# 256 instead of 272 tokens after the first mixer, token-major expert sums, and Exp(-0.5 Ln) in four norms, on one Trainium2 core

## The diff under test

Three parts, made together.

1. From the gates of the first mixer on, all steps of the first block (gates, output projections, addition to the stream, norm, feed-forward) take the columns `N_META:T1`, 256 of them, instead of all 272.
2. The expert sums lie token by token: bank `2c + half` holds 128 tokens by 512 channels. In `down` and `scatter` the activations (or the 0/1 matrix) are now the loaded operand of 128 columns, and the expert's weights (or outputs) the moving one with 512 columns, half as many matmuls. After the loop the sums are copied to SBUF, turned by 16 transposes into banks 4 to 7 and then scaled and added as before.
3. In four norms (the key norm, the group norm, and the two gated norms) ScalarE computes Ln and then Exp with scale -0.5, in place of Sqrt on ScalarE and the reciprocal on VectorE.

The diff; left out at the "..." are further lines of the feed-forward part in which only `T1` becomes `T2` or `N_META:T1` is taken:

```diff
@@ -782,12 +782,12 @@
             @block.scalar
             def _(act):
                 act.wait_ge(dve_s.sem, dve_s.value)
-                act_s.on(S.activation(grow, grow, ACT.Sqrt))
+                act.wait_ge(act_s.sem, act_s.on(S.activation(grow, grow, ACT.Ln)))
+                act_s.on(S.activation(grow, grow, ACT.Exp, scale=-0.5))
 
             @block.vector
             def _(dve):
                 dve.wait_ge(act_s.sem, act_s.value)
-                dve.wait_ge(dve_s.sem, dve_s.on(V.reciprocal(grow, grow)))
                 dve.wait_ge(dve_s.sem, dve_s.on(V.tensor_tensor(kk, kk, grow, ALU.mult)))
 
                 for j in range(CT):
@@ -1222,12 +1222,13 @@
             def _(act):
                 for j in range(CT):
                     act.wait_ge(pe_s.sem, pe0 + 8 + j + 1)
-                    act_s.on(S.activation(gnr[:, j, :], bank[j][:, 0:T1], ACT.Sqrt, bias=eps_gn, scale=1.0 / DH))
+                    act_s.on(S.activation(gnr[:, j, :], bank[j][:, 0:T1], ACT.Ln, bias=eps_gn, scale=1.0 / DH))
+                act.wait_ge(act_s.sem, act_s.value)
+                act_s.on(S.activation(gnr, gnr, ACT.Exp, scale=-0.5))
 
             @block.vector
             def _(dve):
                 dve.wait_ge(act_s.sem, act_s.value)
-                dve.wait_ge(dve_s.sem, dve_s.on(V.reciprocal(gnr, gnr)))
                 dve.wait_ge(dve_s.sem, dve_s.on(V.tensor_tensor(dev, dev, gnr, ALU.mult)))
                 for j in range(CT):
                     n = dve_s.on(V.tensor_scalar(dev[:, j, :], dev[:, j, :], param("ln_x_w", j), param("ln_x_b", j), ALU.mult, ALU.add))
@@ -1239,12 +1240,12 @@
 
         mixer_stack.close()
         over_qkv = Memory(first_kept, after_mixer, FIRST)
-        gates = over_qkv.take(2 * KD, T1)
-        part = over_qkv.take(KD, T1)
-        merged = over_qkv.take(KD, T1)
+        gates = over_qkv.take(2 * KD, T2)
+        part = over_qkv.take(KD, T2)
+        merged = over_qkv.take(KD, T2)
         s_mix = Signal(nc, ctx, "branch_b_gated")
         merge_stack = ExitStack()
-        parts = split_memory(merge_stack, "merge_", 2 * KD, T1)
+        parts = split_memory(merge_stack, "merge_", 2 * KD, T2)
         gates0, parts0 = act_s.value, dve_s.value
 
         def merge(engine, m, psum):
@@ -1259,14 +1260,14 @@
             engine.wait_ge(s_mix.sem, s_mix.on(V.tensor_tensor(merged[:, j, :], psum, gates[:, KD + j, :], ALU.mult)))
             engine.wait_ge(dve_s.sem, parts0 + j + 1)
             return V.tensor_tensor(merged[:, j, :], merged[:, j, :], part[:, j, :], ALU.add)
-        project([xnT, y_sb, y_rw], T1,
+        project([xnT[:, :, N_META:T1], y_sb[:, :, N_META:T1], y_rw[:, :, N_META:T1]], T2,
                 [(7 + m // 4, (m % 4) * P, P, 0) for m in range(2 * KD)]
                 + [(SB_OUT + i, m * P, P, 1 + i) for i in range(2) for m in range(KD)],
                 merge, 7, 6, parts, owner=lambda m: "act" if m < 2 * KD else "dve")
 
         def add_to_stream(engine, m, psum):
-            return V.tensor_tensor(hT[:, m, :], hT[:, m, :], psum, ALU.add)
-        project([merged], T1, [(W_OUT + m // 4, (m % 4) * P, P, 0) for m in range(KD)], add_to_stream, W_OUT, 2, parts,
+            return V.tensor_tensor(hT[:, m, N_META:T1], hT[:, m, N_META:T1], psum, ALU.add)
+        project([merged], T2, [(W_OUT + m // 4, (m % 4) * P, P, 0) for m in range(KD)], add_to_stream, W_OUT, 2, parts,
                 owner=lambda m: "dve")
         merge_stack.close()
 
@@ -1275,16 +1276,16 @@
         arena = ExitStack()
         take = lambda name, shape, dt: arena.enter_context(nc.sbuf_tensor(name, shape, dt))
         MODC = 512
-        fmem = Memory(take("ffn_memory", [P, 4 * T1 + 2 * MODC], F32), 0, 4 * T1 + 2 * MODC)
-        fsig = fmem.take(2, T1)
-        fprod = fmem.take(2, T1)
+        fmem = Memory(take("ffn_memory", [P, 4 * T2 + 2 * MODC], F32), 0, 4 * T2 + 2 * MODC)
+        fsig = fmem.take(2, T2)
+        fprod = fmem.take(2, T2)
         ada = fmem.take(2, MODC)
-        ffn_hi, ffn_lo = take("ffn_hidden_hi", [P, FT, T1], F32R), take("ffn_hidden_lo", [P, FT, T1], F32R)
-        fx_hi, fx_lo = take("ffn_x_hi", [P, KD, T1], F32R), take("ffn_x_lo", [P, KD, T1], F32R)
+        ffn_hi, ffn_lo = take("ffn_hidden_hi", [P, FT, T2], F32R), take("ffn_hidden_lo", [P, FT, T2], F32R)
+        fx_hi, fx_lo = take("ffn_x_hi", [P, KD, T2], F32R), take("ffn_x_lo", [P, KD, T2], F32R)
         norm_stack = ExitStack()
-        nmem = norm_stack.enter_context(nc.sbuf_tensor("ffn_norm", [P, 2, KD, T1], F32))
+        nmem = norm_stack.enter_context(nc.sbuf_tensor("ffn_norm", [P, 2, KD, T2], F32))
         hnT, fsq = nmem[:, 0], nmem[:, 1]
-        rms_norm(hT, hnT, lambda j: param("norm_ffn", j), None, T1, fsq, fsig[:, 0, :])
+        rms_norm(hT[:, :, N_META:T1], hnT, lambda j: param("norm_ffn", j), None, T2, fsq, fsig[:, 0, :])
         with nc.Block() as block:
             @block.scalar
             def _(act):
...
@@ -1389,7 +1390,7 @@
                         pe.wait_ge(s_flo.sem, k + 1)
                         for m in range(KD):
                             for w, x in ((hi, ffn_hi), (hi, ffn_lo), (lo, ffn_hi)):
-                                mm = T.matmul(bank[m][:, 0:T1], w[:, i, m * P:m * P + P], x[:, k, :],
+                                mm = T.matmul(bank[m][:, 0:T2], w[:, i, m * P:m * P + P], x[:, k, :],
                                               start=(k == 0 and w is hi and x is ffn_hi), stop=(k == FT - 1 and w is lo))
                     s_used.on(mm)
                 sum_partitions(2 * N_ADA, 7)
...
@@ -1449,9 +1450,9 @@
                     dve.wait_ge(s_sig.sem, m + 1)
                     if m >= 2:
                         dve.wait_ge(s_flo.sem, m - 1)
-                    s_hid.on(V.tensor_tensor(fprod[:, m % 2, :], bank[b][:, 0:T1], fsig[:, m % 2, :], ALU.mult))
+                    s_hid.on(V.tensor_tensor(fprod[:, m % 2, :], bank[b][:, 0:T2], fsig[:, m % 2, :], ALU.mult))
                     dve.wait_ge(s_hid.sem, 2 * m + 1)
-                    s_hid.on(V.tensor_tensor(fprod[:, m % 2, :], fprod[:, m % 2, :], bank[b + 1][:, 0:T1], ALU.mult))
+                    s_hid.on(V.tensor_tensor(fprod[:, m % 2, :], fprod[:, m % 2, :], bank[b + 1][:, 0:T2], ALU.mult))
                     rest_of(m + CUT)
                     dve.wait_ge(s_fhi.sem, m + 1)
                     s_flo.on(V.tensor_tensor(ffn_lo[:, m, :], fprod[:, m % 2, :], ffn_hi[:, m, :].bitcast(F32), ALU.subtract))
@@ -1462,7 +1463,7 @@
                 modulation(2 * N_ADA)
                 dve.wait_ge(s_ada_sum.sem, 12)
                 for m in range(KD):
-                    dve_s.on(V.tensor_tensor(hT[:, m, :], hT[:, m, :], bank[m][:, 0:T1], ALU.add))
+                    dve_s.on(V.tensor_tensor(hT[:, m, N_META:T1], hT[:, m, N_META:T1], bank[m][:, 0:T2], ALU.add))
                 c0 = ROWS1["b_ada_2"][0]
                 for cb in range(6 * D // MODC):
                     lo, n = cb * MODC // P, MODC // P
@@ -1875,15 +1876,16 @@
                     act.wait_ge(pe_s.sem, pe_s.value)
                     if per_head:
                         for q in range(2):
-                            act_s.on(S.activation(norm[:, 2 * q:2 * q + 2, :], two(bank[q]), ACT.Sqrt, bias=eps_rms, scale=1.0 / P))
+                            act_s.on(S.activation(norm[:, 2 * q:2 * q + 2, :], two(bank[q]), ACT.Ln, bias=eps_rms, scale=1.0 / P))
                     else:
-                        act_s.on(S.activation(norm[:, 0, :], bank[0][:, 0:T2], ACT.Sqrt, bias=eps_rms, scale=1.0 / C))
+                        act_s.on(S.activation(norm[:, 0, :], bank[0][:, 0:T2], ACT.Ln, bias=eps_rms, scale=1.0 / C))
+                    n = GH if per_head else 1
+                    act.wait_ge(act_s.sem, act_s.value)
+                    act_s.on(S.activation(norm[:, 0:n, :], norm[:, 0:n, :], ACT.Exp, scale=-0.5))
 
                 @block.vector
                 def _(dve):
-                    n = GH if per_head else 1
                     dve.wait_ge(act_s.sem, act_s.value)
-                    dve.wait_ge(dve_s.sem, dve_s.on(V.reciprocal(norm[:, 0:n, :], norm[:, 0:n, :])))
                     for h in range(GH):
                         dve_s.on(V.scalar_tensor_tensor(out=sq[:, h, :], in0=o[:, h, :], scalar=gain(h), in1=norm[:, h if per_head else 0, :],
                                                         op0=ALU.mult, op1=ALU.mult))
@@ -2301,13 +2303,14 @@
                     pe.wait_ge(s_lo.sem, n + 1 if e == 0 else n)
                     pe.wait_ge(s_hlo.sem, e + 1)
                     hi, lo = piece_view(w_hi[:, n % 4, :], 2), piece_view(w_lo[:, n % 4, :], 2)
-                    for d in range(KD):
-                        out_ = bank[d // 2][:, (d % 2) * T2:(d % 2) * T2 + T2]
-                        cut = slice(d * P, d * P + P)
-                        for f in range(2):
-                            for w, h in ((hi, hid_hi), (hi, hid_lo), (lo, hid_hi)):
```

(51 more changed lines are left out.)

## What the kernel has to compute

```python
h = concatenate([meta, x])                       # 16 + 256 tokens
# first block: stick-breaking attention and a recurrence along the tokens
kk = kk / maximum(norm(kk), 1e-12)               # per head of 64
y_rw = group_norm_heads(rwkv7_recurrence(...))   # (y - mean) * rsqrt(var + eps)
merged = sigmoid(gate_sb) * (y_sb @ w_sb_out) + sigmoid(gate_rw) * (y_rw @ w_rw_out)
h = h + merged @ w_out
hn = rms_norm(h, norm_ffn)
h = h + (silu(hn @ w_gate) * (hn @ w_up)) @ w_ffn_out      # hidden width 2816
x = rms_norm(h, norm_final)[16:16 + 256]
# second block: gated delta rule (norm per head) and HGRN2 (one norm over all heads)
oA = rms_norm(oA, w) * silu(gateA);  oB = rms_norm(oB, w) * silu(gateB)
x = x + g1 * (concat(oA, oB) @ w_out)
h = rms_norm(x) * (1 + sc2) + sh2
# 64 experts of width 256, 8 of them for each token, and one shared expert
x = x + g2 * (sum_e (silu(h @ Wg[e]) * (h @ Wu[e]) * gate[e]) @ Wd[e] + shared(h))
out = rms_norm(x)
```

## Baseline

| | |
|---|---|
| median of 3 runs | 1966.33 us |
| profiled execution, its time | 1966.13 us |
| its span | 1964.4 us |
| mean granted TensorE clock | 0.894 |
| TensorE matmul busy | 1602.8 us (82%) |
| VectorE busy | 1077.5 us (55%) |
| ScalarE busy | 657.1 us (33%) |
| HBM read | 328.38 MB, 168 GB/s over the span |

### Profiler output for the unedited kernel

One profiled execution on the slowest core, in us unless ns is written; L12 is line 12 of the kernel. 1 busy time (PEld: TensorE's weight loads), 2 busy tenths in 40 slices (PEclk: granted clock), 3 DMA queues, 4 the chain that ended last, 5 costly groups with the idle time before them and its releaser, 6 DMA issues. The chain is left out here.

```text
span 1964.4 us, 28877 instructions
## 1 busy us (share of the span) xinstructions
PE 1602.8 (82%) x11742; PEld 1398.6 (71%) x11742; DVE 1077.5 (55%) x1528; ACT 657.1 (33%) x871; POOL 127.2 (6%) x246
## 2 busy tenths in 40 slices
PE   2995487698688869599553578999999999999997
PEld 1995386598688868399553468777777777777774
DVE  1546661546677653475538556555555555555553
ACT  1333220243433222345113233333334444434341
POOL 5000000000011110000003100000000000000000
PEclk9997685699899879699887778999999999999998
DMA  4340000044477756164000028877778888888881
GB/s 166 129 153 0 1 3 1 1 172 156 156 257 257 246 186 135 43 122 137 1 0 0 1 70 265 281 281 271 271 274 296 293 298 296 295 295 291 301 296 48
DMA packets 217891, 331.42 MB, mean 169 GB/s; under 512 B 8321, under 2 KB 165200, under 8 KB 217760
## 3 DMA queue, kind: packets, MB, share of 16 engines
q1 hardware_dynamic: 206880, 292.68, 43.9%
q0 software_dynamic: 10544, 35.79, 5.5%
q10 hardware_dynamic: 336, 1.11, 0.2%
HBM read 328.38 MB, written 1.18 MB: 168 GB/s over the span
## 5 line engine op out<-in xcount | busy, mean ns | idle before, releaser
L2579 DVE TENSOR_TENSOR weights_lo<-raw_weights,weights_hi 128x2048 fp32r<-128x2048 f32 x99 | 225.4, 2291 | 82.4 <-ACT weights_hi L2487 82.4
L2487 ACT ACTIVATE weights_hi<-raw_weights 128x2048 fp32r<-128x2048 f32 x99 | 187.6, 1918 | 19.1 <-DMA raw_weights<-in_w_gate 19.1
L2294 PE MATMUL bank<-x_hi,weights_hi 128*128 128x256 f32 x544 | 157.8, 290 | 20.4 <-DVE weights_lo L2579 17.7
L506 PE MATMUL bank<-in_x_hi,in_w_hi 128*128 128x256 f32 (+2 forms) x472 | 139.4, 295 | 26.0 <-DVE in_w_lo L483 26.0
L2295 PE MATMUL bank<-x_lo,weights_hi 128*128 128x256 f32 x544 | 156.3, 287 | 0.0
L2296 PE MATMUL bank<-x_hi,weights_lo 128*128 128x256 f32 x544 | 156.2, 287 | 0.0
L506 PE MATMUL bank<-in_x_hi,in_w_lo 128*128 128x256 f32 (+2 forms) x472 | 137.7, 292 | 0.0
L506 PE MATMUL bank<-in_x_lo,in_w_hi 128*128 128x256 f32 (+2 forms) x472 | 137.6, 291 | 0.0
L2294 PEld LDWEIGHTS bank<-x_hi,weights_hi 128*128 128x128 f32 x544 | 106.9, 196 | 24.0 <-DVE weights_lo L2579 23.2
L1379 PE MATMUL bank<-ffn_x_hi,ffn_weights_hi 128*128 128x272 f32 x352 | 108.4, 308 | 15.3 <-DVE ffn_weights_lo L1425 15.3
L2374 PE MATMUL bank<-raw_weights,gathered_pair 128*64 128x512 f32 x512 | 113.4, 595 | 0.0
(11 more groups left out here) (547 smaller groups left out, 4179.0 us busy)
## 6 DMA issues: line engine op xcount, KB each, us to landing
raw_weights<-in_w_gate SPq DMA_DIRECT2D x64, 1024.0 KB, 9.2
raw_weights<-in_w_up SPq DMA_DIRECT2D x64, 1024.0 KB, 10.0
raw_weights<-in_w_down SPq DMA_DIRECT2D x64, 1024.0 KB, 6.8
weight_ring<-in_w_in SPq DMA_DIRECT2D x18, 2048.0 KB, 9.5
modulation_weights<-in_w_ada POOLq DMA_DIRECT2D x48, 512.0 KB, 5.8
weight_ring<-in_w_ffn_in SPq DMA_DIRECT2D x22, 1024.0 KB, 8.1
weight_ring<-in_w_ffn_out SPq DMA_DIRECT2D x5, 2048.0 KB, 12.7
weight_ring<-in_w_out SPq DMA_DIRECT2D x4, 2048.0 KB, 7.7
```

The lines of the kernel that those rows point to most:

```text
L506: mm = T.matmul(bank[m % banks][0:w, 0:n], weights[:, k, :], x[:, r0 + k, :], start=(k == 0 and weights is hi and x is x_hi), stop=(k == r ...
L2294: T.matmul(out_, hi[:, d, cut], x_hi[:, d, :], start=(d == 0), stop=False)
L2487: S.activation(w_hi[:, n % 4, :], raw_w[:, k % RAW, :], ACT.Copy).then_inc(s_hi.sem, 1)
L2579: V.tensor_tensor(w_lo[:, n % 4, :], raw_w[:, k % RAW, :], w_hi[:, n % 4, :].bitcast(F32), ALU.subtract).then_inc(s_lo.sem, 1)
```

## Timing with the edit

The edit saved 1.3% of the run time.

The kernel after took 1940.34 us (median of 4 runs, 1939.1 to 1942.63) against 1966.72 us before; the ratio is 0.9869, with a 95% interval of 0.9851 to 0.9887. That is 26.4 us less, and faster beyond the interval. The forecast was 1937 us, between 1922 and 1951.

What follows compares the result with a forecast made beforehand. It took three different things to bound the time where the change acts, among them serial norms with TensorE waiting. Its terms, 13 + 4.6 + 7 + 1.5 + 6 - 3 = 29 us less, gave 1937 us, between 1922 and 1951 us.

Steps and rivals of the forecast that it cites:

- The norms: Key, group and per-head norms: Ln and Exp replace VectorE's reciprocal, about 4.5, 4.5 and 4.2 us less; 13 us in all.
- TensorE waits for the reciprocal: In the norms, as serial blocks: VectorE's reciprocal of 1088 columns takes 6.95 us while TensorE waits.
- a table load between Ln and Exp: In the norms: Exp in place of the reciprocal costs one more table load of 1.28 us.
- The 16 columns in the merge and the output projection: Merge and output: 768 matmuls at about 6 ns less each give 4.6 us.
- shorter norms and splits: With the 16 columns gone, shorter norms and splits add 1.5 us.
- The 16 columns in the feed-forward part: Feed-forward: 1584 matmuls would give 9.5 us, counted as 7 us because TensorE is only 87% busy there.
- TensorE's busy share of 87%: Feed-forward: TensorE only 87% busy, VectorE at 76%, so 7 us counted instead of 9.5 us.
- The expert loop: Expert loop: 0.3 us for each of 17 `down`, 0.1 us a scatter, pair's scatter share lost; 6 us in all.
- Behind the loop: After the expert loop: the copies and transposes give back 3 us.
- The way to come out slower: Expert loop: token-major order misaligned with weight splits, 2 us more waiting in each of 16 steps, about 1970 us; slower: 0.02.

## Review

### Why the prediction was right but for one term

The forecast summed six terms to 29 us and the kernel became 26.4 us faster (1966.7 to 1940.3 us, ratio 0.9869, interval 0.9851 to 0.9887). The main cause is the serial norms: with only the four norms changed the kernel took 0.993 of the time before, 13.8 us less (9 to 18.5) and half of the whole gain, and the traces show 13.4 us of it in the four norms themselves. With only the 256 columns it took 10.6 us less, with only the token-major sums 3.9 us less, and the three ratios multiply to 0.9857, inside the interval of the joint change.

- **The norms, said 13 us: right.** Three blocks, those of the key norm, the group norm and the per-head norm, hung on a VectorE reciprocal of 1088 or 1024 columns (6.95 and 6.55 us). Its place is taken by a table load of 1.28 us and an Exp of 1.11 or 1.06 us. From ScalarE's first function to VectorE's product the trace shows 8.14, 8.88 and 7.88 us before and 3.56, 4.31 and 3.66 us after, and 2.29 against 2.23 us in the block of 256 columns: 13.4 us. One remark of the forecast, that TensorE waits for the reciprocal, holds for the key norm alone: beside that of the group norm (365.68 to 372.63 us) TensorE worked until 370.1 us, and the gain was the same. The forecast counted a table load between Ln and Exp because the trace before had one at that place in another stage, and all four blocks have it. The Trainium skill says on the page "ScalarE: Activation LUTs", section "Table sets: the hidden batching unit", that Ln and Exp can share one set, so that Ln and then Exp take one load. In this program they take two, of 1.28 us each; the measurement decides. By the page's rule the gain would have been about 5 us larger, an estimate from four loads.
- **The 16 columns in the merge and the output projection, said 4.6 us and part of 1.5 us for shorter norms and splits: right.** From the group norm's end to the first hidden tile of the feed-forward part the time fell from 151.3 to 144.9 us, 6.4 us, and with the columns alone to 144.6 us. In the merge and the output projection before (395 to 497 us) TensorE was 83 to 100% busy.
- **The 16 columns in the feed-forward part, said 7 us: wrong, this is the step that failed.** The second products gave 2.4 us on the average (67.7 us with 272 columns, 65.3 us with 256), near the 3.2 us that 528 matmuls at 6 ns make. The first products (gate and up), with twice as many matmuls, gave nothing in this pair of traces, 172.9 us before and 172.8 us after, and 1.8 us in the means of all (172.9, 172.9 and 175.2 us with 272 columns, 170.9 and 172.8 us with 256), less than two traces of one kind can differ. TensorE was 5.3 us less busy in them and waited 5.2 us more (17.3 to 22.5 us), for VectorE's modulation steps. The forecast took TensorE's busy share of 87% as a discount on the gain. It should have asked what ended the other 13%: a chain of GpSimd issuing a load of modulation weights into one of two buffers, 5.8 us to land, and two VectorE steps before the buffer is free again. TensorE's queue holds column sums that need these steps, and VectorE does the weight splits in the same queue. With a third buffer the stage fell to 150.5 us and the kernel from a ratio of 0.9869 to 0.9741. With 46 of the 48 loads left out the stage took 143.6 us with 272 columns and 136.7 us with 256 (one run each). So the columns are worth 6.9 us there when nothing waits for loads, 4.1 us up to the start of the second products, and with two buffers the waits took all but at most 2 us of it back.
- **The expert loop, said 6 us: nearly right.** A matmul of 512 columns starts 0.23 us after the one before, and two of 256 took 0.24 us, as read from the trace before. A step fell by 0.35 us (45.99 to 45.64 us, with the token-major sums alone too), 0.3 of it in the down product of the expert that runs on all tokens, the rest in the scatter of the single gathered expert. The pair's scatter gave nothing: from the pair's down product to the next step's first product it is 8.86 us in both, since that product starts when VectorE's weight split is done: it waited 1.18 us for it before and 1.25 us after. In all the loop won 5.1 us. The Trainium skill puts the distance of isolated back-to-back matmuls of N columns at N / 2.4 + 2.5 ns at full clock ("TensorE: Matmul & The Clock Gate", section "Back-to-back issue gap"), an estimate from it of 109 and 216 ns for 256 and 512 columns. Here, with new weights for each matmul, the starts are 120 and 228 ns apart: two of 256 columns cost 12 ns more than one of 512, and that is all that halving their number wins. By the page's formula it would be 2.5 ns, an estimate; the measurement decides.
- **Behind the loop, said 3 us given back: a little too much.** The copies and transposes cost 2.1 us (from 4.13 to 6.27 us up to the final norm). The copies of the sums to SBUF run on ScalarE and VectorE at once, and the transposes run ahead of the eight scaled additions, which took 3.2 us before and after.
- **The way to come out slower**, that the token-major order would line the expert loop up badly with the weight splits and cost 2 us in each of 16 steps, did not show: the waits for split weights at the head of the steps were 1.2 us each before and 1.3 us after.

By these readings, 13.4 + 6.4 + 0 + 2.4 + 5.1 - 2.1 gives 25.2 us. The last microsecond is within what unchanged stages differ by from run to run: up to the key norm, where nothing was changed, the profiled executions needed from 193.9 to 198.7 us. From the end of the group norm to the copy behind the first block's last norm, where all that the columns touch lies, the traces with all loads and two buffers took 422.0, 423.7 and 423.3 us with 272 columns and 412.2 and 413.6 us with 256: 10.1 us between the means, where the forecast had 4.6 + 7 + 1.5 = 13.1 us. That the total missed by only 3.3 us is in part luck of sizes: half of the gain came from the norms, which were right, the column terms were 3 us too large, and the loop's shortfall of 0.9 us was made good by as much less behind it.

### What to carry to other kernels

A reciprocal over a whole tile in a serial block is worth replacing even at the price of a table load; count the load for each change of function that the program's own trace shows, not by what could share a set. A TensorE stage that is 87% busy is not 87% bound by TensorE: name what ends its waits, and if it is a round trip of buffers in another engine's queue, shorter matmuls mostly lengthen the wait, while one more buffer gave 22 us here in that stage. Fewer, wider matmuls with loads already hidden win only the fixed part of each start, here 12 ns.

### What was not expected of the hardware

The modulation loads of 512 KB took 5.8 us from issue to landing (4.1 to 9.8 us) in a stage that moved 252 GB/s, and the same stage moved 292 GB/s as soon as a third load could be under way, so two in flight beside the weight ring did not fill the DMA engines. The granted clock followed the waits: in that stage it was 0.91 with two buffers, 0.96 with three, and 0.98 without the loads, so that part of each shortened stage is TensorE running more of the time at 2.4 GHz instead of 1.2 GHz. Of the 22.3 us that the third buffer gave, TensorE's waits are 13.4 us; the other 8.9 us are the same 1128 matmuls in less busy time, 141.3 instead of 150.3 us. The higher clock itself came with the shorter waits, and no run changed the one without the other.
